# Weight tiles of the feed-forward layers moved by 32 bytes in SBUF

### Which function is being tuned?

```python
D_MODEL = 1024; D_FF = 2816; DEPTH = 2

def swiglu(x, wg, wu, wd):
    return (jax.nn.silu(x @ wg) * (x @ wu)) @ wd

for l in range(DEPTH):
    h = swiglu(rmsnorm(x, ffn1_pre_g[l]), ffn1_wg[l], ffn1_wu[l], ffn1_wd[l])
    x = x + 0.5 * rmsnorm(h, ffn1_post_g[l])
    m, new = token_mix(rmsnorm(x, mix_pre_g[l]), ...)      # RWKV-7, RG-LRU and HGRN2 branches, w_in, w_out
    x = x + rmsnorm(m, mix_post_g[l])
    h = swiglu(rmsnorm(x, ffn2_pre_g[l]), ffn2_wg[l], ffn2_wu[l], ffn2_wd[l])
    x = x + 0.5 * rmsnorm(h, ffn2_post_g[l])
```

### Which lines change?

A view of 8 float32r elements (32 bytes on each partition), used by nothing, is put ahead of `wlo0` in `tmp` and ahead of `whi0` in `ov`. All four weight tiles then begin 32 bytes further on in each partition; `uh`, `ul`, `hfh`, `hfl`, `raw` and all else keep their addresses. The halves `H0` and `H1` move with `whi0`. No instruction is added, removed or reordered.

```diff
-        tmp, *wlo = shared("tmp", 13 * T, views=[("wlo0", (BLK,)), ("wlo1", (BLK,))])
+        tmp, _, *wlo = shared("tmp", 13 * T, views=[("lo_shift", (8,)), ("wlo0", (BLK,)), ("wlo1", (BLK,))])
...
-        ov, hfh, hfl, *whi, ovr = shared("ov", 64, T, views=[("hfh", (KF, T)), ("hfl", (KF, T)), ("whi0", (BLK,)), ("whi1", (BLK,))],
-                                         whole=[("ovr", (64, T))])
+        ov, hfh, hfl, _, *whi, ovr = shared("ov", 64, T, views=[("hfh", (KF, T)), ("hfl", (KF, T)), ("hi_shift", (8,)),
+                                                                ("whi0", (BLK,)), ("whi1", (BLK,))],
+                                            whole=[("ovr", (64, T))])
```

### Where does the old version spend its time?

How to read it: one execution, slowest core, us unless ns; L and a number is a source line. 1 busy time by engine, 2 the same in 40 slices (tenths; PEclk the granted TensorE clock), 3 DMA queues, 4 the chain that set the end, 5 groups by cost and what they waited for, 6 DMA issues and landing times.

```text
span 2037.9 us, 36447 instructions
## 1 busy us (share of the span) xinstructions
PE 1990.9 (98%) x15192; PEld 1779.0 (87%) x15192; DVE 1304.6 (64%) x1997; ACT 779.2 (38%) x932; POOL 84.5 (4%) x164
## 2 busy tenths in 40 slices
PE   7999999999999999999999999999999999999998
PEld 6999988777677798999999999987776778999998
DVE  5776387666467676655377755866665676676644
ACT  4444363322332344333344444623324223443332
POOL 1111000000000000000011100000000000000000
PEclk9999999999999999999999999999999999999999
DMA  6888533343323343444458874333443334434442
GB/s 242 306 299 281 185 110 111 116 128 124 136 107 118 134 166 104 144 144 165 165 191 309 300 245 154 132 109 116 137 136 116 115 114 149 145 106 150 156 159 95
DMA packets 60844, 327.03 MB, mean 160 GB/s; under 512 B 7249, under 2 KB 7441, under 8 KB 34481
## 3 DMA queue, kind: packets, MB, share of 16 engines
q1 hardware_dynamic: 43200, 262.99, 37.5%
q0 software_dynamic: 17520, 62.27, 8.6%
HBM read 290.87 MB, written 34.36 MB: 160 GB/s over the span
## 4 chain that ended last, share of the span: by engine, by line
PE 92%; DVE 4%; ACT 1%; DVEq 1%; DMA 1%; issue 1%; SPq 0%
PE dps L702 45%; PE dps L606 11%; PE dps L556 10%; PE mx L756 9%; PE dps L641 8%; PE mx L923 1%; PE mx L658 1%; PE dps L629 1%; DMA raw<-in_wstream 1%; PE mx L939 1%; PE mx L976 1%; PE mx L953 1%; DVE tmp L1791 1%; DVE rs L1483 1%; PE mx L556 1%; DVE ho L1425 1%
## 5 line engine op out<-in xcount | busy, mean ns | idle before, releaser
L1053 ACT ACTIVATE whi<-raw 128x2048 fp32r<-128x2048 f32 (+1 forms) x144 | 269.2, 1869 | 487.3 <-PE dps L702 470.3
L702 PE MATMUL dps<-uh,whi 128*128 128x320 f32 x1408 | 430.2, 306 | 19.8 <-DVE wlo L1422 15.1
L1422 DVE TENSOR_TENSOR wlo<-raw,whi 128x2048 fp32r<-128x2048 f32 x136 | 311.7, 2292 | 209.0 <-ACT whi L1053 203.9
L702 PE MATMUL dps<-uh,wlo 128*128 128x320 f32 x1408 | 434.3, 308 | 0.0
L702 PE MATMUL dps<-ul,whi 128*128 128x320 f32 x1408 | 433.0, 307 | 0.0
L702 PEld LDWEIGHTS dps<-uh,whi 128*128 128x128 f32 x1408 | 264.8, 188 | 25.2 <-issue 18.5
L702 PEld LDWEIGHTS dps<-uh,wlo 128*128 128x128 f32 x1408 | 264.9, 188 | 0.0
L702 PEld LDWEIGHTS dps<-ul,whi 128*128 128x128 f32 x1408 | 264.0, 187 | 0.6
L606 PE MATMUL dps<-u,raw 128*128 128x320 f32 x768 | 235.7, 444 | 0.0
L702 PE MATMUL dps<-hfh,whi 128*128 128x320 f32 x704 | 220.4, 313 | 0.0
L702 PE MATMUL dps<-hfh,wlo 128*128 128x320 f32 x704 | 217.6, 309 | 0.0
(11 more groups left out here) (295 smaller groups left out, 3191.0 us busy)
## 6 DMA issues: line engine op xcount, KB each, us to landing
raw<-in_wstream SPq DMA_DIRECT2D x198, 1024.0 KB, 4.8
u<-in_wstream POOLq DMA_DIRECT2D x44, 512.0 KB, 7.0
split_store<-wha POOLq DMA_DIRECT2D x44, 512.0 KB, 7.5
raw<-in_wstream SPq DMA_DIRECT2D x44, 512.0 KB, 4.1
parts<-split_store SPq DMA_DIRECT2D x44, 512.0 KB, 5.2
hs<-in_st_hgrn POOLq DMA_DIRECT2D x8, 512.0 KB, 5.7
out_o_hgrn<-hs POOLq DMA_DIRECT2D x8, 512.0 KB, 2.9
out_yT<-x SPq DMA_DIRECT2D x2, 1280.0 KB, 4.5
```

Source lines behind the costliest of these rows:

```text
L702: m = pe.matmul(dps[:, 2 * half + c, 0:T], w[:, k, c * P:(c + 1) * P], v[:, k0 + k, :], start=first and k == 0 and i == 0, stop=last and k ...
L1053: return nc.scalar.activation(out, in_, f, **kw)
L1422: return nc.vector.tensor_tensor(out, a, b, op)
```

### How fast was the old version?

| | before |
|---|---|
| time, median of 3 | 2039.18 us (2036.49 to 2040.68) |
| span of the profiled execution | 2037.9 us |
| TensorE matmul busy | 1990.9 us (98%) |
| TensorE weight load busy | 1779.0 us (87%) |
| VectorE busy | 1304.6 us (64%) |
| ScalarE busy | 779.2 us (38%) |
| matmuls of the three-fold products of the feed-forward layers (L702) | 3 x 1408 with `uh`, `ul`; 3 x 704 with `hfh`, `hfl` |

### What did the forecast say?

TensorE was taken to bound the feed-forward layers; 1.7 ns off each of 6336 matmuls, 11 us, would bring 2039 us to 2028 us, between 1992 and 2046. Chances: faster 0.47, within 0.2% 0.31, slower 0.22.

### Faster or slower?

New time over old: 1.0073, so slower.

| | before | after |
|---|---|---|
| time, median of 4 | 2039.6 us | 2053.34 us |
| ratio after / before | | 1.0073 (95%: 1.0061 to 1.0085) |
| span of the profiled execution | 2037.9 us | 2049.9 us |

What follows compares the result with a forecast made beforehand.

Steps and rivals of the forecast that it cites:

- TensorE bounds the feed-forward layers: Feed-forward layers: TensorE on 92% of the chain, VectorE and ScalarE slack; only the 6336 matmuls can move the end.
- The pace depends on addresses: Feed-forward matmuls on `whi`: 142.9 ns with `uh`, `ul`, 146.2 ns with `hfh`, `hfl`; same shapes and clock, different addresses.
- The loss over 133.3 ns: Feed-forward matmuls: 9.5 to 13 ns lost each, 68 us in all; reads half of 64 bytes apart free part.
- A gain of 1.7 ns a matmul: Feed-forward matmuls: a small part of the loss goes, 6336 x 1.7 ns = 11 us, all on the path.
- the strongest way to a slower kernel: Feed-forward matmuls: new distance meets input reads more often, 2 ns a matmul, 13 us, ending at 2052 us; slower 0.22.

### Why was the prediction wrong?

In the feed-forward layers TensorE makes three matmuls for each 128x128 tile of weights: the high part `whi` with the high and the low input, then the low part `wlo` with the high input. The inputs are `uh`, `ul` for the first two matrices of a feed-forward layer (1408 weight tiles in all) and `hfh`, `hfl` for the third (704). "Distance" is the address of the weights minus that of the inputs, within 256 bytes. Times of "three matmuls" are read from start to start.

The main cause of the measured outcome: TensorE reads the next weights while the inputs of the running matmul stream (a load starts 0.01 us behind a matmul's start and takes 0.19 of its 0.31 us), and its pace depends on the distance between the two in memory. Moving the split weights by 32 bytes with the inputs left where they were took the three matmuls of a weight tile with `uh`, `ul` from 433.3 to 443.4 ns and those with `hfh`, `hfl` from 440.0 to 441.6 ns: 1408 x 10.0 + 704 x 1.7 ns = 15.3 us, and the kernel went from 2039.6 to 2053.34 us. With inputs and weights both moved by 32 bytes the kernel took 2039.38 us and 433.4 ns; with inputs moved by 32 and weights by 64, so that only the distance is that of the change, 2054.59 us and 443.3 ns.

Point by point:

- TensorE bounds the feed-forward layers, VectorE and ScalarE have slack, and only the pace of 6336 matmuls can move the end: right. Waits, clock and all counts stayed, and the added steps (15.3 us), with 2.5 us less in the mixer's plain float32 products, account for the 12.0 us that the span grew but for 0.8 us. Why the plain products took less is open; they range by 3.4 us over the kernels run.
- The pace depends on addresses, shown by 142.9 ns with `uh`, `ul` against 146.2 ns with `hfh`, `hfl`: right, and now shown by trial. The two readings are too low, since they count matmuls that overlap the edges of a stretch: from starts they are 433.3 / 3 = 144.4 and 440.0 / 3 = 146.7 ns. So 11.1 and 13.3 ns lay over the 133.3 ns of 320 columns at 2.4 GHz, where 9.5 and 13 were read, and the gap between the stages was 2.2 ns, not 3.3. With the weights 128 bytes further the two stages changed places (440.0 and 433.5 ns for the three, 2043.71 us).
- The loss over 133.3 ns comes from both reads standing at the same residue of 64 bytes, so that half of 64 bytes apart would free part of it: this is the step that failed. The evidence beside it already spoke against it: both stages had that residue and yet different paces, so 64 bytes could not be what told them apart. Standing 32 bytes off it did not free any of the loss and added to it. The period is wider. With the weights moved by 64 bytes the kernel took 2041.94 us and 435.6 ns instead of 433.3, and with a move by 128 bytes the two stages changed places, so the distance within 256 bytes fits the mean pace in every kernel run. No kernel was run with a move by 256 bytes. But from one weight tile to the next the distance changes by 1024 - 1280 = -256 bytes, and in the kernel before both kinds of tile took the same 433.4 and 433.3 ns. The stage with `uh`, `ul` stood at 128 and 192 bytes (to `whi` and `wlo`), the best of the ten pairs of distances timed, before the change; none of the moves tried from there gained anything.

| distance to `whi`, `wlo` within 256 bytes | seen in | three matmuls, ns |
|---|---|---|
| 128, 192 | `uh`, `ul` before; `hfh`, `hfl` with both moved by 128 | 433.3; 433.5 |
| 192, 0 | `uh`, `ul` with both moved by 64 | 435.6 |
| 0, 64 | `hfh`, `hfl` before; `uh`, `ul` with both moved by 128 | 440.0; 440.0 |
| 128, 224 | `uh`, `ul` with `wlo` alone moved by 32 | 440.0 |
| 0, 96 | `hfh`, `hfl` with `wlo` alone moved by 32 | 440.0 |
| 64, 128 | `hfh`, `hfl` with both moved by 64 | 440.1 |
| 32, 96 | `hfh`, `hfl` after the change | 441.6 |
| 160, 192 | `uh`, `ul` with `whi` alone moved by 32 | 441.7 |
| 32, 64 | `hfh`, `hfl` with `whi` alone moved by 32 | 442.1 |
| 160, 224 | `uh`, `ul` after the change | 443.4 |

- A gain of 1.7 ns a matmul, 11 us in all: wrong in sign. The steps grew by 15.3 us / 6336 = 2.4 ns a matmul. The side that was called the strongest way to a slower kernel, a new distance that is worse by 2 ns a matmul and ends at 2052 us, is what happened, at 2053.34 us; it deserved more than a chance of 0.22, since with a fast and a slow distance both in view and nothing known of the one in between, the faster stage had more matmuls to lose with (4224 against 2112).

The Trainium skill, page "SBUF — State Buffer", section "Who interferes with whom", gives TensorE two independent read ports, one for moving data and one for weight loads, and holds that TensorE never waits on anyone. Page "TensorE: Matmul & The Clock Gate" of the Trainium skill, section "Step-by-step: what each phase is for", adds that loading the next weights takes no read bandwidth from the running matmul. These runs don't agree for float32r with 128x320 inputs: the same instructions take 433.3 to 443.4 ns per three by the distance of the two operands alone. The measurement decides. That the two reads get in each other's way is inferred from the dependence on their distance; no trace shows the event itself.

What stays open: where in the chip they meet, and what part of the 433.3 - 400 = 33.3 ns that remain at the best distance, over three times 320 columns at 2.4 GHz, is of this kind.

### What carries over to other kernels?

When float32r weight loads and matmuls of this kind (a new 128x128 weight tile for each 320 columns) run back to back and nothing else binds, lay weights and inputs out by their distance in the partition, not by the alignment of either: here it was worth up to 10 ns in 433. Time a few distances over 256 bytes before choosing, for both the high and the low tile, since a step of 64 bytes is not the period and the parts don't add up. Other types and widths were not tried. Two stages of one kernel with the same shapes and different pace are a hint that one of them stands at a better distance: compare their addresses before moving anything.

### What did the runs show of the hardware?

- The pace is exact and repeatable: the same distances gave the same mean steps to 0.1 ns in kernels that placed them elsewhere (140.0, 145.8, 147.5 ns in the kernel before and with everything moved by 32 bytes).
- A step depends on more than the pair read in it. With only the low weights moved the step `uh` x `whi` to `ul` x `whi`, in which `whi` and `uh` are read, went from 140.0 to 148.0 ns. After the change the steps alternate from one weight tile to the next (440.0 and 446.7 ns for three), though the distances within 256 bytes are the same for all. A period of 512 bytes would alternate so, but doesn't explain it: with inputs and weights of the changed kernel moved on by another 32 bytes, which keeps every distance, the tiles that took 440.0 ns took 446.7 and the others 440.0, in all four feed-forward layers. The mean stayed. What sets the order is open.
- VectorE and ScalarE, which write and read the same tiles, leave no mark on it: in the kernel before, the 140.1 ns from `uh` x `whi` to the next start are the same whether VectorE is busy (952 cases) or idle (367).
- Plain float32 products lost almost nothing: eight of them take 2.32 us before and after, and the median step from one to the next is 269 ns in both, where 2 x 133.3 would be 266.7; their operands were not moved against each other, so whether they have a bad distance wasn't tried.
